# Gated recurrence on Trainium2: one block of own-position scores and one diagonal for both directions of a head, half-width masked copies, and the first level's quarter alone

**Trace summary.** One profiled execution on the slowest core, in us unless ns is written; L12 is line 12 of the kernel. 1 busy time (PEld: TensorE's weight loads), 2 busy tenths in 40 slices (PEclk: granted clock), 3 DMA queues, 4 the chain that ended last, 5 costly groups with the idle time before them and its releaser, 6 DMA issues.

```text
span 2229.9 us, 26958 instructions
## 1 busy us (share of the span) xinstructions
PE 2108.7 (95%) x10048; PEld 1637.4 (73%) x10048; DVE 1484.1 (67%) x2641; ACT 917.9 (41%) x1737; POOL 15.5 (1%) x15
## 2 busy tenths in 40 slices
PE   4888999999998999999999999999999989999998
PEld 2665567777666776577888887788888777888886
DVE  6567775667365599977565555899999965343433
ACT  3344453344443342344233233665666634232231
POOL 1000000000000000000000000000000000000000
PEclk8999998999998999999999999999999999999999
DMA  8422222343223221134555551111111112232321
GB/s 327 170 97 73 88 71 71 132 143 114 95 92 105 68 67 48 38 133 151 180 191 177 186 187 61 57 58 50 55 49 56 48 50 82 86 104 95 94 95 57
DMA packets 65985, 228.77 MB, mean 103 GB/s; under 512 B 7105, under 2 KB 9281, under 8 KB 65729
## 3 DMA queue, kind: packets, MB, share of 16 engines
q1 hardware_dynamic: 65856, 227.05, 30.6%
HBM read 224.93 MB, written 2.10 MB: 102 GB/s over the span
## 4 chain that ended last, share of the span: by engine, by line
PE 78%; DVE 14%; ACT 4%; issue 3%; DMA 1%; SPq 0%; DVEq 0%; ACTq 0%
PE bank L377 20%; PE bank L379 20%; PE bank L378 20%; DVE arena L1737 6%; PE bank L1999 4%; PE bank L649 2%; PE bank L683 1%; PE bank L1188 1%; PE bank L1213 1%; DVE w_lo L315 1%; PE bank L2036 1%; PE bank L1202 1%; DVE arena L497 1%; ACT arena L1231 1%; PE bank L933 1%
## 5 line engine op out<-in xcount | busy, mean ns | idle before, releaser
L377 PE MATMUL bank<-h_hi,w_hi 128*128 128x512 f32 (+1 forms) x1616 | 666.0, 412 | 24.8 <-DVE h_lo L643 13.2
L379 PE MATMUL bank<-h_hi,w_lo 128*128 128x512 f32 (+1 forms) x1616 | 638.3, 395 | 0.0
L378 PE MATMUL bank<-h_lo,w_hi 128*128 128x512 f32 (+1 forms) x1616 | 636.1, 394 | 0.0
L306 ACT ACTIVATE w_hi<-w_raw 128x1024 fp32r<-128x1024 f32 (+3 forms) x293 | 290.9, 994 | 300.0 <-PE bank L379 289.5
L315 DVE TENSOR_TENSOR w_lo<-w_raw,w_hi 128x1024 fp32r<-128x1024 f32 (+3 forms) x290 | 332.8, 1149 | 88.4 <-ACT w_hi L306 88.0
L377 PEld LDWEIGHTS bank<-h_hi,w_hi 128*128 128x128 f32 (+1 forms) x1616 | 307.8, 190 | 99.6 <-issue 28.7
L379 PEld LDWEIGHTS bank<-h_hi,w_lo 128*128 128x128 f32 (+1 forms) x1616 | 306.5, 190 | 68.6
L378 PEld LDWEIGHTS bank<-h_lo,w_hi 128*128 128x128 f32 (+1 forms) x1616 | 308.0, 191 | 61.2 <-issue 4.1
L377 PE MATMUL bank<-a_hi_t,w_hi 128*128 128x512 f32 x512 | 203.0, 396 | 0.0
L378 PE MATMUL bank<-a_lo_t,w_hi 128*128 128x512 f32 x512 | 203.0, 396 | 0.0
L379 PE MATMUL bank<-a_hi_t,w_lo 128*128 128x512 f32 x512 | 202.9, 396 | 0.0
(11 more groups left out here) (254 smaller groups left out, 2475.0 us busy)
## 6 DMA issues: line engine op xcount, KB each, us to landing
w_raw<-weights_dram SPq DMA_DIRECT2D x261, 512.0 KB, 3.6
ada_raw<-ada_dram SPq DMA_DIRECT2D x128, 512.0 KB, 3.6
arena<-ada_dram SPq DMA_DIRECT2D x8, 1024.0 KB, 15.8
w_raw<-weights_dram SPq DMA_DIRECT2D x16, 256.0 KB, 2.6
xT<-x_dram SPq DMA_DIRECT2D x1, 2048.0 KB, 14.4
out_dram<-xT SPq DMA_DIRECT2D x8, 256.0 KB, 2.2
tables<-tables_dram SPq DMA_DIRECT2D x1, 1536.0 KB, 19.8
w_raw<-weights_dram SPq DMA_DIRECT2D x8, 144.0 KB, 3.5
```

The lines of the kernel that those rows point to most:

```text
L306: nc.scalar.activation(WH[:, slot, 0:w], RAW[:, raw, 0:w], ACT.Copy).then_inc(w_hi_ready, 1)
L377: nc.tensor.matmul(o, WH[:, slot, cols], self.hi(k), start=(k == 0), stop=False)
L378: nc.tensor.matmul(o, WH[:, slot, cols], self.lo(k), start=False, stop=False)
L379: last = nc.tensor.matmul(o, WL[:, slot, cols], self.hi(k), start=False, stop=(k == self.K - 1))
```

**Starting point.**

| | us |
|---|---|
| median of 3 runs (lowest, highest) | 2232.5 (2225.56, 2234.05) |
| the profiled execution's own time | 2231.72 |
| its span in the trace | 2229.9 |
| TensorE busy with matmuls, whole span | 2108.7 (95%) |
| VectorE busy, whole span | 1484.1 (67%) |
| ScalarE busy, whole span | 917.9 (41%) |
| masked copies (L2012): first start to last start | 1416.2 to 1808.0 |

**Task.**

```python
def _chunk_scan(q, logf, k, v):
    ...
        bcum = jnp.cumsum(lfc, axis=2)
        o_inter = jnp.einsum("bgtk,bgkv->bgtv", qc * jnp.exp(bcum), state)
        diff = bcum[:, :, :, None, :] - bcum[:, :, None, :, :]
        decay = jnp.exp(jnp.where(causal[:, :, None], diff, -jnp.inf))
        scores = jnp.einsum("bgtk,bgtsk,bgsk->bgts", qc, decay, kc)
        o = o_inter + jnp.einsum("bgts,bgsv->bgtv", scores, vc)
...
    q2 = dirs(q, q)
    v2 = dirs(v, v)
    z2 = dirs(z_f, z_b)
    ...
    out = _chunk_scan(q2, logf, k2, v2)
    ...
    o = out[:, :, 0] + out[:, ::-1, 1]
```

**Change tried.** Event 0 is made once for a head: VectorE adds the keys of both directions into KK (`add_keys`), TensorE makes one product of KK with the queries, and one diagonal is picked into A. Both directions then write their levels into the same A (forward above the diagonal, backward below it), and `pv_own` runs once for a head, after 15 events instead of 8 and 8. Event 1 (level 64) scores only the 64x64 quarter that counts, and a plain copy of that quarter on 64 partitions takes the place of the masked copy. The masked copies of the other levels run over only those half of the columns that the mask can select. KK takes the place in memory of R, which now shares SQ's; a wait on that account moves from `root_act` to `square_act`.

```diff
+            def add_keys(self, dve, h):
+
+                K = self.head(h)["K"]
+                dve.wait_ge(self.k_made.sem, self.k_made.at(2 * h + 2))
+                if h:
+                    dve.wait_ge(self.scored.sem, self.scored.at(self.event(2 * h - 2, 0) + 1))
+                nc.vector.tensor_tensor(self.KK, K[:, 0, :], K[:, 1, :], ALU.add).then_inc(self.k_added.sem, 1)
+
             def score_pe(self, pe, u, p):
 
-                e = 8 * u + p
+                e, d = self.event(u, p), u % 2
                 if e >= 2:
                     pe.wait_ge(self.picked.sem, self.picked.at(e - 1))
                 if p == 0:
-                    pe.wait_ge(self.k_made.sem, self.k_made.at(u + 1))
+                    pe.wait_ge(self.k_added.sem, self.k_added.at(u // 2 + 1))
                     pe.wait_ge(self.q_made.sem, self.q_made.at(u // 2 + 1))
+                    lhs, rhs = self.KK, self.head(u // 2)["Q"]
                 else:
                     g = len(LEVELS) * u + p - 1
                     pe.wait_ge(self.ready.sem, self.ready.at(g + 1))
-                b = self.head(u // 2)
+                    lhs = rhs = self.X[:, g % 2, :]
                 for j in range(NT):
                     c = slice(j * P, (j + 1) * P)
-                    lhs = self.X[:, g % 2, c] if p else b["K"][:, u % 2, c]
-                    rhs = self.X[:, g % 2, c] if p else b["Q"][:, c]
-                    last = nc.tensor.matmul(bank[4 + e % 2][:, c], lhs, rhs, start=True, stop=True)
+                    if p == 1:
+                        keys, queries = 64 * d, 64 - 64 * d
+                        last = nc.tensor.matmul(bank[4 + e % 2][keys:keys + 64, j * P + queries:j * P + queries + 64], lhs[:, j * P + keys:j * P + keys + 64],
+                                                rhs[:, j * P + queries:j * P + queries + 64], start=True, stop=True)
+                    else:
+                        last = nc.tensor.matmul(bank[4 + e % 2][:, c], lhs[:, c], rhs[:, c], start=True, stop=True)
                 last.then_inc(self.scored.sem, 1)
 
             def pick(self, dve, u, p):
...
-                else:
-                    dve.wait_ge(self.picked.sem, self.picked.at(e))
-                    nc.vector.copy_predicated(A3, MASKS[:, u % 2, p - 1, :].unsqueeze(1).to_broadcast([P, NT, P]), b3).then_inc(self.picked.sem, 1)
+                    return
+                dve.wait_ge(self.picked.sem, self.picked.at(e))
+                if p == 1:
+                    keys, queries = slice(64 * d, 64 * d + 64), slice(64 - 64 * d, 128 - 64 * d)
+                    nc.vector.tensor_copy(A3[keys, :, queries], b3[keys, :, queries]).then_inc(self.picked.sem, 1)
+                else:
+                    m = LEVELS[p - 1]
+                    half = slice(m, 2 * m) if d == 0 else slice(0, m)
+                    A4, b4 = (a.rearrange("p (t b c) -> p t b c", t=NT, c=2 * m)[:, :, :, half] for a in (self.A, bank[4 + e % 2][:]))
+                    mask = MASKS[:, d, p - 1, :].rearrange("p (b c) -> p b c", c=2 * m)[:, :, half]
+                    nc.vector.copy_predicated(A4, mask.unsqueeze(1).to_broadcast([P, NT, P // (2 * m), m]), b4).then_inc(self.picked.sem, 1)
...
-            def pv_own(self, pe, u):
-                h = u // 2
-                pe.wait_ge(self.picked.sem, self.picked.at(8 * u + 8))
-                for r in range(NT):
-                    last = nc.tensor.matmul(bank[6 + h % 2][:, self.tile(u, r)], self.VT[:, self.order(u, r), :], self.A[:, self.tile(u, r)],
-                                            start=False, stop=True, skip_group_check=True)
+            def pv_own(self, pe, h):
+
+                pe.wait_ge(self.picked.sem, self.picked.at(15 * h + 15))
+                for j in range(NT):
+                    c = slice(j * P, (j + 1) * P)
+                    last = nc.tensor.matmul(bank[6 + h % 2][:, c], self.VT[:, j, :], self.A[:, c], start=False, stop=True, skip_group_check=True)
                 last.then_inc(self.pv.sem, 1)
...
                     self.part(pe, 0)
-                    if u:
-                        H.pv_own(pe, u - 1)
-                    H.score_pe(pe, u, 0)
+                    if d == 0:
+                        if h:
+                            H.pv_own(pe, h - 1)
+                        H.score_pe(pe, u, 0)
                     H.score_pe(pe, u, 1)
...
                 H.mult(dve, g)
                 if l == 0:
+                    if d == 0:
+                        H.add_keys(dve, h)
                     if u:
                         H.pick(dve, u - 1, len(LEVELS))
                     if u < 15:
                         H.scan(dve, u + 1)
-                elif l == 1:
+                elif l == 1 and d == 0:
                     H.pick(dve, u, 0)
                 if l:
                     H.pick(dve, u, l)
```

More of the change, by code:

```diff
@@ L1780, in __init__ @@
                 self.diff, self.exped, self.ready = signal("level_diff").take(N), signal("level_exp").take(N), signal("level_ready").take(N)
-                self.scored, self.picked = signal("level_scored").take(8 * U), signal("level_picked").take(8 * U)
-                self.crossed, self.copied, self.pv = signal("cross_scored").take(2 * U), signal("cross_copied").take(2 * U), signal("pv_done").take(2 * U)
+                self.scored, self.picked = signal("level_scored").take(15 * 8), signal("level_picked").take(15 * 8)
+                self.crossed, self.copied, self.pv = signal("cross_scored").take(2 * U), signal("cross_copied").take(2 * U), signal("pv_done").take(3 * 8)
+                self.k_added = signal("keys_added").take(8)
                 self.scanned, self.chunk_diff, self.chunk_exp = signal("scanned").take(NT * U), signal("chunk_diff").take(U), signal("chunk_exp").take(3 * U)
@@ L1793, in __init__ @@
                 self.QS, self.KE, self.E2, self.AX, self.VT = view(38, (7, P)), view(41.5, (S,)), view(43.5, (S,)), view(45.5, (6 * P,)), view(48.5, (NT, P))
-                self.SQ, self.R, self.T, self.G1, self.G2 = view(50.5, (S,)), view(52.5, (S,)), view(54.5, (S,)), view(56.5, (S,)), view(76, (S,))
+                self.SQ, self.KK, self.T, self.G1, self.G2 = view(50.5, (S,)), view(52.5, (S,)), view(54.5, (S,)), view(56.5, (S,)), view(76, (S,))
+                self.R = self.SQ
                 self.SIG_Q, self.SIG_G, self.OH, self.ET = view(78, (S,)), view(80, (S,)), view(60, (8, S)), STAT[:, 90:94]
@@ L1797, in __init__ @@
                 bank_read[2], bank_read[3] = (self.copied.sem, self.copied.at(2 * U)), (self.rooted.sem, self.rooted.at(16))
-                bank_read[4] = bank_read[5] = (self.picked.sem, self.picked.at(8 * U))
+                bank_read[4] = bank_read[5] = (self.picked.sem, self.picked.at(15 * 8))
                 bank_read[6] = bank_read[7] = (self.applied.sem, self.applied.at(16))
@@ L1944, in cross_pe, with crosses @@
                 nc.tensor.matmul(bank[3][:, 2 * P:3 * P], self.KE[:, self.tile(u, 2)], self.QS[:, 2, :], start=True, stop=True).then_inc(self.crossed.sem, 1)
+            @staticmethod
+            def crosses(u):
+                return 3 * (u // 2) + u % 2 + 1
             def cross_act(self, act, u):
                 if u:
-                    act.wait_ge(self.pv.sem, self.pv.at(2 * u - 1))
+                    act.wait_ge(self.pv.sem, self.pv.at(self.crosses(u - 1)))
                 for i in range(2):
@@ L1981, in mult, with event @@
                 nc.vector.tensor_tensor(x[:, :, m:2 * m], e[:, :, m:2 * m], right[:, :, m:2 * m], ALU.mult).then_inc(self.ready.sem, 1)
+            @staticmethod
+            def event(u, p):
+                return 15 * (u // 2) + 7 * (u % 2) + p
+            def add_keys(self, dve, h):
[4 more added lines that the diff above has]
+                nc.vector.tensor_tensor(self.KK, K[:, 0, :], K[:, 1, :], ALU.add).then_inc(self.k_added.sem, 1)
             def score_pe(self, pe, u, p):
-                e = 8 * u + p
+                e, d = self.event(u, p), u % 2
                 if e >= 2:
@@ L2007, in pick @@
                     if u:
-                        dve.wait_ge(self.pv.sem, self.pv.at(2 * u))
+                        dve.wait_ge(self.pv.sem, self.pv.at(3 * (u // 2)))
                     nc.vector.tensor_tensor(A3, b3, ident.unsqueeze(1).to_broadcast([P, NT, P]), ALU.mult).then_inc(self.picked.sem, 1)
-                else:
-                    dve.wait_ge(self.picked.sem, self.picked.at(e))
-                    nc.vector.copy_predicated(A3, MASKS[:, u % 2, p - 1, :].unsqueeze(1).to_broadcast([P, NT, P]), b3).then_inc(self.picked.sem, 1)
+                    return
[3 more added lines that the diff above has]
+                    nc.vector.tensor_copy(A3[keys, :, queries], b3[keys, :, queries]).then_inc(self.picked.sem, 1)
+                else:
+                    m = LEVELS[p - 1]
[3 more added lines that the diff above has]
```

(17 more changed lines are left out.)

**Outcome.** The kernel needs nearly the same time, 0.34% less.

The changed kernel takes 2226.66 us, the median of 20 runs (2219.8 to 2230.61), against 2232.43 us for the kernel before in 20 runs of its own. The ratio, estimated from all 40 runs, is 0.9966 with a 95% interval of 0.9958 to 0.9974: about 7.6 us are saved (5.8 to 9.4; the two medians lie 5.8 us apart), where 17.5 were forecast. The profiled execution has a span of 2225.0 us (before: 2229.9).

What follows compares the result with a forecast made beforehand. TensorE was taken to bound heads 0 to 6, with VectorE close behind; in head 7 both count in part. The sum 7 x 2.2 + 3.5 - 2 was given as 17 to 18 us saved, time 2215 us, range 2204 to 2227.

Steps and rivals of the forecast that it cites:

- TensorE's work comes off the end one for one: Heads 0 to 6: TensorE, busy 40.00 us of 40, is the bound, so its cut counts fully; VectorE's mostly buys slack.
- VectorE does not become the limit because its cut is the larger: Per head: VectorE's cut of 4.4 us exceeds TensorE's of up to 2.7 us, so VectorE does not become the new limit.
- The two score and value products that go: TensorE, per head: one score event and one own-values product go, about 0.89 us each, 1.78 us together.
- The two 64x64 quarters in place of full score products: TensorE, per head: half the columns should halve each event, saving 0.45 us each, 0.9 us; half of it taken as doubtful.
- The 14 masked copies of a head shorter by 0.31 us each: VectorE, per head: masked copies go from 730 ns towards 416 ns, 0.31 us each, 4.4 us per head.
- One diagonal less against one key addition more: VectorE, per head: one diagonal pick goes, one full-width key addition comes, about 0.68 us each, which cancels.
- The feared cost of the key addition ahead of the last masked copy: Key addition precedes the previous head's last pick, for which the own-values product waits: a cost of 0.3 us a head.
- Head 7, with no projection beside it: Last head: both engines have gaps, so both kinds of savings count in part; it may give 3 to 4 us.
- The strongest way to the other side: Offset 64x64 products break TensorE's pipelining and merged head starts wait 3 us or more each: about 2238 us; slower 0.06.

**Why the prediction was right in direction and wrong in size.**

The prediction said 2215 us, 17.5 us faster. Measured were 2226.66 us, a ratio of 0.9966 (0.9958 to 0.9974), 7.6 us faster; the median still lies inside the range given, at its upper end, and a change within 0.5% had been given a chance of 0.22. Faster was right; the size was not, and one step of the mechanism failed. A woven head, below, is one of the heads 0 to 6, beside which TensorE also projects the next head's input.

**The main cause of the measured outcome.** The change takes 1.96 us of TensorE's time from each of heads 1 to 6, but the head gets only 0.93 us shorter (50.57 to 49.64 us, between two of the output scales that run once a head), because the chain over VectorE and ScalarE was nearly as long as TensorE's stream and became the limit in the middle of the head. With the masked copies at full width again and TensorE's cut kept, a head took 50.39 us and the kernel 1.0001 times the time before (0.9988 to 1.0013); with the narrower copies alone, a head stayed at 50.57 us and the ratio was 1.0000 (0.9985 to 1.0014). So TensorE was the limit before, as the prediction said, and the gain needs both parts of the change.

**"TensorE's work comes off the end one for one", and VectorE does not become the limit because its cut is the larger: this step failed.** It was read from TensorE busy for 40.00 us of 40 and a chain of waits over TensorE alone. Both were true of the kernel before, and both say only that TensorE waited for nothing; they do not say by how little the others were ahead of it. Comparing the two cuts did not say it either: VectorE's work in a head did fall by more (47.84 to 44.90 us) than TensorE's 1.96 us, and VectorE was idle for 4.74 us of the head after the change. What counts is the order in one stretch: in the head of the kernel before that was measured, VectorE went on for 41 us after the output scale without a pause of over 0.11 us. After the change TensorE stands still for 0.78 us in each woven head, at the second direction's third level, for a product that VectorE makes late, since VectorE waited 0.72 us for a sigmoid step that ScalarE runs after two exponentials of the chunk sums and one for the keys. Putting 0.89 us of products back on TensorE in that stretch cost nothing (head 49.63 us, kernel 0.9968 times before). Moving the key and sigmoid steps, and VectorE's product with that sigmoid, one level later, with no work removed, brought the head from 49.64 to 48.96 us, so this order is what held 0.68 us of the 1.03 us lost. With the copies of the last two levels all but left out as well, the head came down to 48.61 us, TensorE's own stream without a pause, and the kernel to 0.9932 times the time before; this is where the 1.96 us come from.

**The two score and value products that go, 1.78 us a head: right.** The two 64x64 quarters in place of full score products were mis-sized: 0.9 us a head was named and half of it counted. These lines of the trace show the full event in the kernel before and then the quarter in the changed kernel, each between projection matmuls (start us, us):

```profile
1593.90 0.39 PE L379 MATMUL bank<-h_hi,w_lo 128*128 128x512 f32 x1
1594.13 1.05 PE L1999 MATMUL bank<-arena 128*128 128x128 f32 x8
1594.94 0.48 PE L377 MATMUL bank<-h_hi,w_hi 128*128 128x512 f32 x1
```

```profile
1588.69 0.40 PE L379 MATMUL bank<-h_hi,w_lo 128*128 128x512 f32 x1
1589.02 0.68 PE L2020 MATMUL bank<-arena 128*64 128x64 f32 x8
1589.63 0.50 PE L377 MATMUL bank<-h_hi,w_hi 128*128 128x512 f32 x1
```

From L379 to the next L377 the full event (L1999) takes 1.04 us and the quarter (L2020) 0.94. The products do get shorter: from the first record to the start of the last 0.46 us passes instead of 0.78 (the eight records less the length of one, 0.22 and 0.27 us). But the first of them starts 0.33 us after L379 instead of 0.23, and the projection matmul behind starts 0.15 us after the last instead of 0.03. So a quarter saves 0.10 us, two save 0.2, and 1.78 + 0.2 agrees with the 1.96 us above. The Trainium skill, page "TensorEngine Tiling (Array Packing)", section "Key Properties", says that changing the tiling mode drains TensorE; by that rule short pauses were due where the 64-column products begin and end, and the trace agrees with 0.10 and 0.12 us. No run shows that the drain is what takes them.

**The 14 masked copies of a head shorter by 0.31 us each, 4.4 us: mis-sized.** The levels 64 to 4 went to 0.41 to 0.45 us, but the records of the levels 2 and 1 stayed at 0.71 to 0.75. VectorE's busy time in a head fell by 2.94 us, about what ten copies shorter by 0.3 us give. It mattered, since VectorE was in the chain: with the copies of these two levels all but left out, a head took 49.20 us, and 48.61 us together with the later ScalarE steps, against 48.96 us with these steps alone.

**One diagonal less against one key addition more: right.** 0.69 us went and 0.68 us came. The feared cost of the key addition ahead of the last masked copy, 0.3 us a head, did not appear as a wait of TensorE in the woven heads.

**Head 7, with no projection beside it, 3 to 4 us: wrong.** From its first subtraction to the end of the program 471.0 us became 472.0. The waits of the stretch show other waits in the place of the shorter copies: VectorE's for ScalarE's high halves went from 6.1 to 8.2 us, TensorE's for VectorE's level products from 6.9 to 8.2 us. After a standstill of TensorE of about 4 us in both kernels the clock fell to half, for longer in the changed kernel's profile (windows of the kernel before, then of the changed one, around the drop; the granted clock is the third column from the right):

```profile
1775.10:1778.50 3.40, 3.40 (x8) 2.32 (x7) 0.50 (x2) 1.83 (x3) 0.00 (x0) 0.50 0.00 0
```

```profile
1767.20:1774.00 6.80, 5.53 (x15) 4.14 (x16) 2.52 (x6) 2.92 (x6) 0.00 (x0) 0.50 0.19 74
```

A clock of 0.50 is the level of 1.2 GHz. In the run with 0.89 us of products put back, whose head 7 is the changed one plus one set of products, the same stretch was low for 3.4 us, and from head 7's first subtraction to the low half of its output, its last step on VectorE, 55.6 us passed, against 56.9 in the changed kernel and 56.4 before. The kernel before with the narrower copies alone was low for 6.8 us in its profile, as the changed kernel was, and took 57.8 us. So about 1 us of head 7 hangs on the length of the low stretch in one execution, and between profiles with the same length head 7 was 0.8 and 0.9 us shorter with the change, not 3.5. That was read from four profiles, and not tried by an experiment of its own; why the savings do not count in head 7 stays open.

**Sum.** Heads 0 to 6: 8.6 us in the profiles, where 7 x (2.2 - 0.3) = 13.3 was forecast; head 7 and the tail: -1.0 us for 3.5 forecast. Together 7.6 us, in agreement with the ratio. The prediction's own sum, 7 x 2.2 + 3.5 - 2, is 16.9 and not 17 to 18; that is small beside the miss.

**The strongest way to the other side**, 64x64 products that break TensorE's pipelining and 3 us of waiting at each merged start, did not come: a quarter costs 0.22 us in pauses before and behind it, and at the start of a head the changed kernel's products follow one another with no pause over 0.11 us.

**What to carry to other kernels.**

Where one engine is full and the next is at 95%, a cut on the first arrives only as far as the chain over the others allows, and sums of busy time do not show how far that is. Here VectorE's work in a head fell by more than TensorE's (2.94 us against 1.96), and still 1.03 us of TensorE's cut was lost, mostly because in one place VectorE and ScalarE wait for each other. A busy share and a chain of waits name the limit but not how close the runner-up is; a second engine that runs on without a pause for most of the cycle, as VectorE did here for 41 us of a head of 50.57, is a sign that it is close. Once a cut has landed, look at the first place where the formerly full engine waits: moving two ScalarE steps and the VectorE product behind them one level later gave back 0.68 of the 1.03 us.

**What was not expected of the hardware.**

A masked copy of 256 elements per partition took 0.41 to 0.45 us while its runs were 4 elements or longer, and 0.71 to 0.75 us, as much as the full 512, with runs of two and one (VectorE's next instruction started 0.52 us after these, against 0.62 us after the full width); VectorE's product of halves with the same runs took 0.40 to 0.43 us at every level. Why the short runs cost the copy and not the product stays open. The records of 64-column products into half the array start 0.065 us apart (0.46 us in seven steps), against 0.11 us (0.78 us) for 128 columns, but 0.10 us is lost ahead of the first and 0.12 us behind the last: a quarter of the work saved a tenth of the time.
